# Three reorderings in a fused RWKV-7, attention, mLSTM and Fourier kernel: bonus adds, decay tile reads, first context tiles

## The chip, the core and the metric

The kernel runs as one program on one core of a Trainium2 chip. The metric is the device time of one execution in microseconds; the median of the runs counts. All time rows come from one profiled execution, in which TensorE (PE), its weight loads (PEld), VectorE (DVE), ScalarE (ACT), GpSimd (POOL) and the DMA queues of SyncE (SP) and ScalarE were recorded.

## What is computed

Two blocks of two layers each follow one another over 512 tokens of width 1024, all in float32: an RWKV-7 time mix and an MLP, a forgetting attention and an MLP, then an mLSTM layer (with 256 context tokens) and a Fourier layer. The change touches the first layer's time mix and the inputs of the mLSTM layer. Cut to these:

```python
def rwkv7_time_mix(h, ...):
    xx = token_shift(h) - h
    xr, xw, xk, xv, xa, xg = (h + xx * mu[j] for j in range(6))
    r, k, v = xr @ wr, xk @ wk, xv @ wv
    w_log = -softplus(-(w0 + tanh(xw @ w1) @ w2)) - 0.5      # decay
    a = sigmoid(a0 + (xa @ a1) @ a2)
    g = sigmoid(xg @ g1) @ g2
    ...
    y = wkv7_scan(r, exp(-exp(w_log)), k, v, -kk, kk * a)    # state recurrence, in chunks here
    y = group_norm(y) * ln_w + ln_b
    bonus = sum(r * k * r_k) * v                             # per head
    return ((y + bonus) * g) @ wo

# second block, layer 0
h  = rmsnorm(x, norm_g) * (1 + sc) + sh                      # 512 tokens, x = rms_norm of the first block's result
hc = rmsnorm(ctx, norm_g) * (1 + scc) + shc                  # 256 context tokens
xm, o_pre, z = split(h @ w_in); the same for hc
```

## The kernel before, in words

Activations lie transposed: 128 channels on the partitions, tokens along the free axis, so a tensor of width 1024 is eight tiles (KT = 8). A product in float32 is made from float32r parts: each operand is split into a high part (rounded) and a low part (the rest), and three matmuls (high by high, high by low, low by high) are summed in PSUM. Every engine's program is written out by hand, in a block per stage, and semaphores order the engines; at a block's end all engines meet. The order in which an engine's work is written is the order in which it runs.

**Weights.** Weight blocks of 128x2048 come from HBM through two raw slots (`wraw`, RAW = 2). GpSimd splits each into `whi` and `wlo` (L530, L534), also with two slots (SPL = 2). SP issues a load into a raw slot only when the block that lay there has been split: `load_weights` waits on `w_split`. `split_weights(pool, upto)` splits all blocks before number `upto`; the plan's order around the change is `wr`, `w1a1`, `g1`, `w2`, `wk`, `a2`, `wv`, `g2`, `wo` (four blocks, each two output tiles), then the first MLP.

**Time mix inputs (block at L938).** ACT and DVE make the mixed inputs tile by tile: `keep` (ACT, L1157) and `mixing` (DVE, L1046) make the sum in PSUM, `round_mix` (ACT, L1164) its high part, `mix_low` (DVE, L1052) its low part. `high(n)` does `keep` and `round_mix` n times. PE has three accumulator banks in this block; each product tile is freed by its ACT read (`read_out`, L1176). After `g1` (two tiles, read as `hidg` through a sigmoid) PE makes the eight decay tiles (`w2`), between them a `qk_product` and a `fold_product` (small products for the mLSTM layer, made early), then `wk`, whose input is the mix that `high` finishes here. The eight reads of the decay tiles go to `cum`.

**End of the recurrence and the output projection (block at L1432).** GpSimd splits `g2` and the first block of `wo`, then adds the bonus tiles (`arena[:, 25 + p]`) to the normed tiles `r_sb` (L1638). DVE multiplies each sum with the gate product in PSUM (L1533), ACT rounds it (L1504), DVE makes the low part (L1538), and PE runs the four blocks of `wo` over the eight tiles. Meanwhile modulation vectors for the next stages are made by DVE from 1 MB blocks (`mod_w`, L1525) with a row that ACT puts through Silu; DVE adds each `wo` tile to x (L1550) between such blocks: blocks 4 and 5 behind tile 0, 6 and 7 behind tile 1, and so on. SP's queue in this stage, with the semaphores that each entry waits for:

```order
L480 DMA wraw<-wst 128x2048 [waits w_split] x2
L1457 DMA mod_w_2040<-wcond 128x2048 [waits squares_paired]
L1463 DMA mod_row<-crow 128x1024
L1457 DMA mod_w_2041<-wcond 128x2048 [waits squares_paired]
L1457 DMA mod_w_2042<-wcond 128x2048
L1457 DMA mod_w_2043<-wcond 128x2048
L1457 DMA mod_w_2044<-wcond 128x2048 [waits y_added]
```

The second of the two `wraw` loads (`wo` 2) waits for the split of `wo` 0; `y_added` counts GpSimd's adds, and the last entry needs all eight. The change leaves this queue as it is. Four more `mod_w` blocks and x itself (2 MB) come through ACT's queue.

**mLSTM inputs (block at L2878).** `scale_h` (DVE, L3189) multiplies a tile with its gain and its norm into PSUM, `round_h` (ACT, L3120) adds the shift and rounds, `part_h` (DVE, L3195) makes the low part. Items 0 to 7 are the context tiles, 8 to 15 the latent tiles. `h_run(lo, hi)` does `scale_h` one ahead of `part_h`. The norm of the latents needs a chain of small operations (`root`, `inverse_root`, the mean of squares, a second root); the context's norm is ready when the block begins. PE's first product goes over the context tiles, after `fold_product(14)`; a matmul spread of `stat2[:, 2]` stands in it ahead of the third tile.

Of the kernel before, what the change touches and what calls it, by code (L numbers as in the profile page):

```python
# [26 lines left out]
KT = D // P  # L27
# [354 lines left out]
def program(nc, A, out, plan, vat, cat):  # L382
    ctx = ExitStack()
    with ctx:
        book = Book(nc, ctx)
        PE, AC, VE, GP, SP = book.engines
        sem = book.sem
# [40 lines left out]
        def V(name, i=None, n=1):  # L428
            at, width = vat[name]
            return vec[:, at:at + width] if i is None else vec[:, at + i:at + i + n]  # L430
# [257 lines left out]
        def root(e, rooted, at=7):  # L688
            e.activation(stat[:, 0], ps[:, at, :4], ACT.Sqrt, bias=C("epsn"), scale=1.0 / D).then_inc(*rooted.inc())  # L689
# [248 lines left out]
        with nc.Block() as block:  # L938
# [207 lines left out]
            def _(act):  # L1146
# [20 lines left out]
                def high(n):  # L1167
                    for _ in range(n):
                        if parts_made[0] < len(mixes):
                            keep()  # L1170
                        round_mix()

                def read_out(dst, func, bias=0.0, rows=slice(0, P)):
                    b = bank()
                    act.wait_ge(*AC.need(acc_ready))
                    act.activation(dst, ps[rows, b], func, bias=bias).then_inc(*AC.up(acc_free[b]))  # L1176
# [44 lines left out]
                high(4)  # L1221
                hidden_half(1, ACT.Copy)
                act.wait_ge(*hid_ready.at(2))
                for n in range(2):
                    high(3)
                    hidden(hidg[:, n], ACT.Sigmoid, sgh[:, n])
                high(2)

                def root_lengths():

# [1 line left out]
                    act.activation(kk_len[:], ps[:, 7], ACT.Sqrt).then_inc(*kk_rooted.inc())  # L1232
                for g in range(KT):
                    read_out(cum[:, g], ACT.Sigmoid, V("w0", g))
                    if g == 3:
                        qk_read_out(act, 0, 7)
                    elif g == 6:
                        fold_read_out(act, 0, 7)
# [193 lines left out]
        with nc.Block() as block:  # L1432
# [183 lines left out]
            @block.gpsimd  # L1616
            def _(pool):
                def stepped(o):
                    o.then_inc(*inverse_step.inc())
                    pool.wait_ge(*inverse_step.at(inverse_step.made))  # L1620
                for hf in HALVES:
                    pool.wait_ge(*blk_in.at(16 * (hf + 1)))
                    for s in range(1, 31):
                        n = 31 - s
                        part = tmp[:, :s * n].rearrange("p (i j) -> p i j", j=n)
                        row = tt[:, s:s + 1, s + 1:].broadcast_to([P, s, n])
                        col = tt[:, 0:s, s:s + 1].broadcast_to([P, s, n])
                        stepped(pool.tensor_tensor(part, row, col, ALU.mult))
                        stepped(pool.tensor_tensor(tt[:, 0:s, s + 1:], tt[:, 0:s, s + 1:], part, ALU.add))
                    stepped(pool.memset(tt.rearrange("p s t -> p (s t)")[:, 0::33], 1.0))  # L1630
                    pool.tensor_copy(tn, tt.rearrange("p s t -> p t s")).then_inc(*inverted.inc())
                pool.wait_ge(*corrected_by.at(nth["ER", 3, 1][1]))
                pool.memset(yrows[:].bitcast(F32), 0.0).then_inc(*y_cleared.inc())
                split_weights(pool, firsts["wo"][1] + 1)
                for p in range(KT):
                    pool.wait_ge(*vb_shifted.at(p + 1))
                    pool.wait_ge(*by_dve.at(nth["SP", p][1]))
                    pool.tensor_tensor(r_sb[:, p], r_sb[:, p], arena[:, 25 + p], ALU.add).then_inc(*y_added.inc())  # L1638
                project_pool(pool)
# [1238 lines left out]
        with nc.Block() as block:  # L2878
# [194 lines left out]
            def _(act):  # L3073
# [43 lines left out]
                def round_h(n):  # L3117
                    src, gain, norm, shift, k, part, width = h_of(n)
                    act.wait_ge(*scaled.at(n + 1))
                    act.activation(h2h[:, k, part], ps[:, 4 + n % 2, :width], ACT.Identity, bias=shift).then_inc(*rounded.inc())  # L3120
                root(act, rooted)
                act.wait_ge(*mean_made.at(2))
                act.activation(stat2[:, 1], ps[:, 7, 8:12], ACT.Sqrt, bias=C("epsn")).then_inc(*rooted2.inc())
                fold_read_out(act, 14, 2)
                for n in range(KT + 3):
                    round_h(n)
                first_context(0)
                for n in range(KT + 3, 2 * KT):
# [55 lines left out]
            def _(dve):  # L3184
# [13 lines left out]
                def h_run(lo, hi):  # L3198
# [2 lines left out]
                        if n > lo:  # L3201
                            part_h(n - 1)
                    part_h(hi - 1)
                dve.memset(gacc[:], 0.0).then_inc(*VE.up(sem("dve")))
                inverse_root(dve, rooted, inverted)
                dve.wait_ge(*inverted.at(1))
                dve.scalar_tensor_tensor(ps[:, 7, 8:12], ps[:, 7, 4:8], 1.0 / D, stat[:, 1], ALU.mult, ALU.mult).then_inc(*mean_made.inc())
                dve.wait_ge(*mean_made.at(1))
                dve.tensor_tensor(ps[:, 7, 8:12], ps[:, 7, 8:12], stat[:, 1], ALU.mult).then_inc(*mean_made.inc())
                dve.tensor_copy(stat2[:, 0], stat[:, 1]).then_inc(*VE.up(sem("dve")))  # L3210
                h_run(0, 2)
                dve.wait_ge(*rooted2.at(1))
                dve.reciprocal(ps[:, 7, 12:16], stat2[:, 1]).then_inc(*gain_made.inc())
                dve.wait_ge(*gain_made.at(1))
                dve.tensor_tensor(stat2[:, 2], ps[:, 7, 12:16], stat[:, 1], ALU.mult).then_inc(*inverted2.inc())
                h_run(2, KT)
                dve.wait_ge(*spread2.at(1))
                h_run(KT, 2 * KT)
                chain = sem("dve")
                dve.wait_ge(*VE.last())  # L3220

# [909 lines left out]
```

## Time and profile before

| | us |
|---|---|
| median of 3 runs | 2545.86 |
| lowest and highest | 2544.88, 2550.26 |
| the profiled execution | 2549.13 |
| its span | 2547.3 |
| PE busy in it | 2452.7 (96%) |
| GpSimd, DVE, ACT busy | 1536.1, 1245.2, 743.6 |

The span is the time from the first to the last recorded instruction; 1.8 us lie around it. A row of the order of time shows start, duration, engine, line, operation, output and inputs; the square bracket gives the engine's idle time just before and what ended it.

### The profile page before, as it was taken

How to read it: one execution, taken by the hardware profiler on the slowest of the kernel's cores; microseconds unless marked ns; L12 is line 12 of the kernel's file. 1: busy time of each engine (PE TensorE's matmuls, PEld its weight loads, DVE VectorE, ACT ScalarE, POOL GpSimd, SP SyncE). 2: the span in 40 equal slices, each digit the busy share in tenths (PEclk: the TensorE clock that was granted, in tenths of full speed). 3: DMA queues.
4: the chain of work that ended last, by engine and by line, in shares of the span. 5: the costliest groups of instructions: out<-in, count | busy, mean ns of one | idle time of the engine just before them, and what ended most of it. 6: DMA issues, size and time to landing. Idle time of an engine off the chain costs nothing. (4 is left out here: it accounts for less than half of the span.)

```text
span 2547.3 us, 36273 instructions
## 1 busy us (share of the span) xinstructions
PE 2452.7 (96%) x14664; PEld 1925.6 (76%) x14664; DVE 1245.2 (49%) x1849; ACT 743.6 (29%) x1439; POOL 1536.1 (60%) x784
## 2 busy tenths in 40 slices
PE   5999988999999999999999999999999999999998
PEld 4777766788888777667888877888775478787886
DVE  7647257775562244454444437877485643121112
ACT  5744423331120212543311212333324431111210
POOL 6874717677777776016988873533262067754774
PEclk9999999999999999999999999999999999999999
DMA  7322436566652222104656522323334273311221
GB/s 276 108 83 80 121 97 264 211 243 231 231 215 93 99 90 99 40 18 142 228 206 229 214 100 95 117 116 116 151 138 147 102 303 126 114 66 67 83 99 66
DMA packets 90334, 358.28 MB, mean 141 GB/s; under 512 B 27337, under 2 KB 41289, under 8 KB 52946
## 3 DMA queue, kind: packets, MB, share of 16 engines
q1 hardware_dynamic: 65712, 229.79, 24.9%
q10 hardware_dynamic: 24482, 126.50, 13.1%
q8 instruction: 103, 1.69, 0.3%
q14 instruction: 37, 0.30, 0.0%
HBM read 317.18 MB, written 39.06 MB: 140 GB/s over the span
## 5 line engine op out<-in xcount | busy, mean ns | idle before, releaser
L530 POOL TENSOR_TENSOR whi<-wraw,con_sb 128x512 fp32r<-128x512 f32 (+1 forms) x305 | 622.0, 2059 | 826.8 <-PE ps L586 606.5
L534 POOL TENSOR_TENSOR wlo<-wraw,whi 128x512 fp32r<-128x512 f32 (+1 forms) x305 | 796.4, 2632 | 12.9
L586 PE MATMUL ps<-hh,whi 128*128 128x512 f32 x936 | 365.7, 391 | 0.0
L586 PE MATMUL ps<-hh,wlo 128*128 128x512 f32 x936 | 364.2, 389 | 0.0
L586 PE MATMUL ps<-hl,whi 128*128 128x512 f32 x936 | 364.2, 389 | 0.0
L586 PEld LDWEIGHTS ps<-hh,whi 128*128 128x128 f32 x936 | 175.7, 188 | 41.0 <-issue 4.3
L586 PEld LDWEIGHTS ps<-hh,wlo 128*128 128x128 f32 x936 | 175.7, 188 | 36.7
L586 PEld LDWEIGHTS ps<-hl,whi 128*128 128x128 f32 x936 | 175.7, 188 | 35.9
L586 PE MATMUL ps<-midh,whi 128*128 128x512 f32 x512 | 199.7, 390 | 0.0
L586 PE MATMUL ps<-midh,wlo 128*128 128x512 f32 x512 | 199.2, 389 | 0.0
L586 PE MATMUL ps<-midl,whi 128*128 128x512 f32 x512 | 199.2, 389 | 0.0
L2373 DVE TENSOR_TENSOR midl<-rsq,midh 128x512 fp32r<-128x512 f32 x64 | 110.6, 1729 | 153.8 <-ACT midh L2330 153.8
L586 PE MATMUL ps<-h2h,whi 128*128 128x512 f32 (+1 forms) x464 | 173.6, 374 | 0.8 <-ACT hb L3635 0.7
L586 PE MATMUL ps<-h2l,whi 128*128 128x512 f32 (+1 forms) x464 | 171.3, 369 | 0.0
L586 PE MATMUL ps<-h2h,wlo 128*128 128x512 f32 (+1 forms) x464 | 171.1, 369 | 0.0
L2216 DVE SCALAR_TENSOR_TENSOR cond_w<-cond_w,ps 128x1024 f32<-128x1024 f32 x136 | 159.9, 1211 | 0.0
L2324 ACT ACTIVATE relu<-ps 128x512 f32<-128x512 f32 x64 | 38.3, 599 | 381.4 <-PE ps L586 364.9
L2379 DVE SCALAR_TENSOR_TENSOR x<-ps,mod,x 128x512 f32<-128x512 f32 x64 | 48.0, 750 | 189.1 <-PE ps L586 189.1
L586 PEld LDWEIGHTS ps<-midh,whi 128*128 128x128 f32 x512 | 96.1, 188 | 20.9 <-issue 1.1
L586 PEld LDWEIGHTS ps<-midh,wlo 128*128 128x128 f32 x512 | 96.1, 188 | 20.1
L586 PEld LDWEIGHTS ps<-midl,whi 128*128 128x128 f32 x512 | 96.1, 188 | 19.7
L3240 DVE SCALAR_TENSOR_TENSOR ps<-xm,vec_sb,ps 128x441 f32<-128x441 f32 (+3 forms) x160 | 105.1, 657 | 5.2
(518 smaller groups left out, 4618.5 us busy)
## 6 DMA issues: line engine op xcount, KB each, us to landing
wraw<-wst SPq DMA_DIRECT2D x162, 1024.0 KB, 4.8
cond_w<-wcond ACTq DMA_DIRECT2D x68, 1024.0 KB, 4.8
first_w<-wcond SPq DMA_DIRECT2D x8, 1024.0 KB, 14.0
mod_w<-wcond SPq DMA_DIRECT2D x8, 1024.0 KB, 13.4
d_v<-key_and_query ACTq DMA_DIRECT2D x4, 1536.0 KB, 5.4
d_s<-ssb ACTq DMA_DIRECT2D x4, 1536.0 KB, 5.2
sld<-d_s SPq DMA_DIRECT2D x4, 1536.0 KB, 6.3
vld<-d_v SPq DMA_DIRECT2D x16, 384.0 KB, 3.5
```

The lines of the kernel that those rows point to most:

```text
L530: o = pool.tensor_tensor(whi[:, s, c], wraw[:, f, c], C("zero").broadcast_to([P, width]), ALU.add)
L534: o = pool.tensor_tensor(wlo[:, s, c], wraw[:, f, c], whi[:, s, c].bitcast(F32), ALU.subtract)
L586: o = e.matmul(ps[:, b, :nt], w[:, k, mc], x[:, k0 + k, t0:t0 + nt], start=first and k == 0 and j == 0, stop=final and k == nk - 1 and j == 2)
L2216: o = dve.scalar_tensor_tensor(cond_w[n % 2][:, m], cond_w[n % 2][:, m], 1.0, row_at[r], ALU.mult, ALU.mult, accum_out=cond_to[layer][2 * ...
L2324: act.activation(relu[:, n % 4], ps[:, b], ACT.Relu).then_inc(*AC.up(acc_free[b]))
L2373: dve.tensor_tensor(midl[n // KT % 2][:, n % KT], rsq[:, n % 4], midh[n // KT % 2][:, n % KT].bitcast(F32), ALU.subtract).then_inc(*mid_lo ...
L2379: dve.scalar_tensor_tensor(x_sb[:, m], ps[:, b], mod[layer][:, 40 + m:41 + m], x_sb[:, m], ALU.mult, ALU.add).then_inc(*VE.up(acc_free[b]))
L3240: dve.scalar_tensor_tensor(dst, src, w(kh, kw), dst, ALU.mult, ALU.add).then_inc(*VE.up(chain))
```

## The change

Three places are written in another order. In the block at L938 ACT no longer makes three mix tiles between the two `hidg` reads; it reads both, makes one mix tile, and then makes one more behind each of the `cum` reads 0, 1, 3 and 5. In the block at L1432 GpSimd adds the first four bonus tiles ahead of the split of `wo`'s first block and the last four behind it. In the block at L2878 the first two context tiles are scaled, rounded and parted before the second root, the clearing of `gacc` moves behind the last tile, and the copy of the inverse root into `stat2[:, 0]`, which a later stage reads, becomes a second reciprocal of `stat[:, 0]` between the context and the latent tiles.

```diff
                 act.wait_ge(*hid_ready.at(2))
+                high(3)
                 for n in range(2):
-                    high(3)
                     hidden(hidg[:, n], ACT.Sigmoid, sgh[:, n])
-                high(2)
+                high(1)
...
                 for g in range(KT):
                     read_out(cum[:, g], ACT.Sigmoid, V("w0", g))
+                    if g in (0, 1, 3, 5):
+                        high(1)
...
-                split_weights(pool, firsts["wo"][1] + 1)
                 for p in range(KT):
+                    if p % 4 == 0:
+                        split_weights(pool, firsts["wo"][1] + p // 4)
                     pool.wait_ge(*vb_shifted.at(p + 1))
                     pool.wait_ge(*by_dve.at(nth["SP", p][1]))
                     pool.tensor_tensor(r_sb[:, p], r_sb[:, p], arena[:, 25 + p], ALU.add).then_inc(*y_added.inc())
...
                 root(act, rooted)
+                round_h(0)
+                round_h(1)
                 act.wait_ge(*mean_made.at(2))
...
-                for n in range(KT + 3):
+                for n in range(2, KT + 3):
                     round_h(n)
...
-                dve.memset(gacc[:], 0.0).then_inc(*VE.up(sem("dve")))
+                scale_h(0)
+                scale_h(1)
                 inverse_root(dve, rooted, inverted)
...
-                dve.tensor_copy(stat2[:, 0], stat[:, 1]).then_inc(*VE.up(sem("dve")))
-                h_run(0, 2)
+                part_h(0)
+                part_h(1)
...
                 h_run(2, KT)
+                dve.reciprocal(stat2[:, 0], stat[:, 0]).then_inc(*VE.up(sem("dve")))
                 dve.wait_ge(*spread2.at(1))
                 h_run(KT, 2 * KT)
+                dve.memset(gacc[:], 0.0).then_inc(*VE.up(sem("dve")))
```

On ACT, in the block of the time mix inputs, from the second `hidg` read on, before (`hpad` to `ps` is `keep`, `mixhb` is the rounded mix):

```order
L1176 ACTIVATE hidg<-ps 128x512
L1181 ACTIVATE sgh<-hidg 128x512
L1157 ACTIVATE ps<-hpad,small_sb 128x512
L1164 ACTIVATE mixhb<-ps 128x512
L1157 ACTIVATE ps<-hpad,small_sb 128x512
L1164 ACTIVATE mixhb<-ps 128x512
L1176 ACTIVATE cum<-ps,vec_sb 128x512 x4
L791 ACTIVATE qk_gate_w<-qk_gate_w 128x128
L795 ACTIVATE qk_out<-ps 128x512
L797 DMA d_qk<-qk_out 128x512
L1176 ACTIVATE cum<-ps,vec_sb 128x512 x3
```

and now, from the second `sgh` on:

```order
L1157 ACTIVATE ps<-hpad,small_sb 128x512
L1164 ACTIVATE mixhb<-ps 128x512
L1176 ACTIVATE cum<-ps,vec_sb 128x512 x2
L1157 ACTIVATE ps<-hpad,small_sb 128x512
L1164 ACTIVATE mixhb<-ps 128x512
L791 ACTIVATE qk_gate_w<-qk_gate_w 128x128
L795 ACTIVATE qk_out<-ps 128x512
L797 DMA d_qk<-qk_out 128x512
L1176 ACTIVATE cum<-ps,vec_sb 128x512 x2
L1157 ACTIVATE ps<-hpad,small_sb 128x512
L1164 ACTIVATE mixhb<-ps 128x512
L1176 ACTIVATE cum<-ps,vec_sb 128x512
```

The last piece begins with the pair behind the second `cum` read: two reads and two pairs of the new run stand ahead of it. The seventh read is now the single one at the end, with a pair in front of it.

On GpSimd, in the block of the recurrence's end, before, from the split of `g2` on:

```order
L530 TENSOR_TENSOR whi<-wraw,con_sb 128x2048 [waits w_loaded0]
L534 TENSOR_TENSOR wlo<-wraw,whi 128x2048 [waits w_high]
L530 TENSOR_TENSOR whi<-wraw,con_sb 128x2048 [waits w_loaded1]
L534 TENSOR_TENSOR wlo<-wraw,whi 128x2048 [waits w_high]
L1638 TENSOR_TENSOR arena_all<-arena_all 128x512 [waits squares_paired,bonus_shifted] x8
```

and now:

```order
L530 TENSOR_TENSOR whi<-wraw,con_sb 128x2048 [waits w_loaded0]
L534 TENSOR_TENSOR wlo<-wraw,whi 128x2048 [waits w_high]
L1641 TENSOR_TENSOR arena_all<-arena_all 128x512 [waits squares_paired,bonus_shifted] x4
L530 TENSOR_TENSOR whi<-wraw,con_sb 128x2048 [waits w_loaded1]
L534 TENSOR_TENSOR wlo<-wraw,whi 128x2048 [waits w_high]
L1641 TENSOR_TENSOR arena_all<-arena_all 128x512 [waits squares_paired,bonus_shifted] x4
```

Four adds moved ahead of the second split, which is that of `wo` 0.

On DVE, at the start of the block of the mLSTM inputs, before:

```order
L3204 MEMSET gacc 128x768
L693 RECIPROCAL stat<-stat 128x4
L3207 SCALAR_TENSOR_TENSOR ps<-ps,stat 128x4
L3209 TENSOR_TENSOR ps<-ps,stat 128x4
L3210 COPY stat<-stat 128x4
L3189 SCALAR_TENSOR_TENSOR ps<-ctx_sb,coef,ps 128x256 x2
L3195 SCALAR_TENSOR_TENSOR h2l<-ps,ada,h2h 128x256 x2
```

and now:

```order
L3194 SCALAR_TENSOR_TENSOR ps<-ctx_sb,coef,ps 128x256 x2
L693 RECIPROCAL stat<-stat 128x4
L3213 SCALAR_TENSOR_TENSOR ps<-ps,stat 128x4
L3215 TENSOR_TENSOR ps<-ps,stat 128x4
L3200 SCALAR_TENSOR_TENSOR h2l<-ps,ada,h2h 128x256 x2
```

The two scales stand first, and neither the clearing nor the copy is ahead of the first low halves.

## Rows read from the trace of the kernel before

**Rows 1.** Waits of PE: line, releaser, us in total, times, longest.

```profile
PE ps L2988 <- DVE h2l L3195: 4.2, 1, 4.2
...
PE ps L1659 <- DVE arena_all L2120: 3.6, 1, 3.6
...
PE ps L586 <- ACT cum L1176: 2.6, 1, 2.6
```

**Rows 2.** ACT in order of time, time mix inputs: start, duration, instruction.

```profile
109.12 0.68 ACT L1157 ACTIVATE ps<-hpad,small_sb 128x512 f32<-128x512 f32 x1
...
112.57 0.59 ACT L1176 ACTIVATE hidg<-ps 128x512 f32<-128x512 f32 x1
...
113.73 0.68 ACT L1157 ACTIVATE ps<-hpad,small_sb 128x512 f32<-128x512 f32 x1
...
115.91 2.49 ACT L1176 ACTIVATE cum<-ps,vec_sb 128x512 f32<-128x512 f32 x4
...
120.81 0.69 ACT L1176 ACTIVATE cum<-ps,vec_sb 128x512 f32<-128x512 f32 x1
```

**Rows 3.** PE in order of time, start of `wk`.

```profile
121.75 0.47 PE L618 MATMUL ps<-mixhb,whi 128*128 128x512 f32 x1 [0.29 <-ACT cum L1176]
```

**Rows 4.** GpSimd in order of time, end of the recurrence and output projection.

```profile
403.36 4.59 POOL L534 TENSOR_TENSOR wlo<-wraw,whi 128x2048 fp32r<-128x2048 f32 x1
407.91 9.93 POOL L1638 TENSOR_TENSOR arena_all<-arena_all 128x512 f32<-128x512 f32 x8
...
443.63 3.60 POOL L530 TENSOR_TENSOR whi<-wraw,con_sb 128x2048 fp32r<-128x2048 f32 x1 [3.09 <-DMA wraw<-wst]
```

**Rows 5.** DVE in order of time, the same stage.

```profile
409.27 0.70 DVE L1533 TENSOR_TENSOR ps<-ps,arena_all 128x512 f32<-128x512 f32 x1 [3.88 <-POOL arena_all L1638]
...
450.93 1.22 DVE L1525 SCALAR_TENSOR_TENSOR mod_w<-mod_w,ps 128x1024 f32<-128x1024 f32 x1 [0.99 <-DMA mod_w<-wcond]
...
466.50 0.74 DVE L1550 SCALAR_TENSOR_TENSOR x<-ps,mod,x 128x512 f32<-128x512 f32 x1
```

**Rows 6.** PE in order of time, first and last matmul of `wo`.

```profile
420.74 0.48 PE L618 MATMUL ps<-hh,whi 128*128 128x512 f32 x1
...
464.17 0.40 PE L586 MATMUL ps<-hh,wlo 128*128 128x512 f32 x1
```

**Rows 7.** SP's queue in order of time, the same stage.

```profile
407.98 0.33 SPq L480 DMA_DIRECT2D wraw<-wst  x1
...
408.82 0.43 SPq L1463 DMA_DIRECT2D mod_row<-crow  x1
```

**Rows 8.** Stretches: us, busy by engine (instructions), TensorE clock, DMA share, GB/s.

```profile
405.00:408.00 3.00, 2.16 (x10) 1.46 (x8) 0.36 (x2) 0.00 (x0) 3.00 (x2) 1.00 0.00 0
...
411.00:414.00 3.00, 1.85 (x4) 1.18 (x5) 3.00 (x6) 1.20 (x2) 3.00 (x3) 0.50 1.02 426
...
453.00:456.00 3.00, 3.00 (x14) 2.47 (x14) 3.00 (x7) 0.60 (x1) 2.01 (x1) 1.00 0.94 355
```

**Rows 9.** DVE in order of time, start of the mLSTM inputs.

```profile
1548.79 0.70 DVE L3204 MEMSET gacc<- 128x768 f32 x1 [5.86 <-PEq L2179]
1549.41 0.12 DVE L693 RECIPROCAL stat<-stat 128x4 f32<-128x4 f32 x1
...
1549.84 2.02 DVE L3210 COPY stat<-stat 128x4 f32<-128x4 f32 x1
1551.77 0.87 DVE L3189 SCALAR_TENSOR_TENSOR ps<-ctx_sb,coef,ps 128x256 f32<-128x256 f32 x2
```

**Rows 10.** GpSimd at the same place.

```profile
1548.23 3.60 POOL L530 TENSOR_TENSOR whi<-wraw,con_sb 128x2048 fp32r<-128x2048 f32 x1 [9.78 <-POOLq L2179]
```

**Rows 11.** PE at the same place: its first context matmul.

```profile
1553.43 0.55 PE L2988 MATMUL ps<-h2h,whi 128*128 128x256 f32 x1 [4.20 <-DVE h2l L3195]
```

**Rows 12.** Stretch without PE work at that place, columns as in rows 8.

```profile
1549.30:1551.00 1.70, 0.00 (x0) 0.00 (x0) 1.63 (x5) 0.52 (x3) 1.70 (x1) 0.50 1.07 448
```

**Rows 13.** DMA issues from 370 to 480: count, KB each, us to landing.

```profile
x<-xT ACTq DMA_DIRECT2D x1, 2048.0 KB, 12.1
```

## The prediction, made before the changed kernel was run

> **What bounds the kernel now.** I read the PE waits of the whole span first, then the three stages that the diff touches, engine by engine. TensorE is busy for nearly the whole span, so almost any other engine may be slower without cost; what counts is where PE itself waits. In the list of its waits each edit has its entry: 4.2 us for the first low half of the mLSTM inputs, 3.6 us for a DVE product that stands behind GpSimd's bonus adds, and 2.6 us for the reads of the decay tiles [rows 1]. Together that is 10.4 us, about the most that the change could give by what it aims at. The question in each stage is what is late next.
>
> **Part A, decay tiles between mixes.** ACT reads eight `cum` tiles out of three PSUM banks, and beforehand makes the last mix tiles of `wk`'s input, each a scale and a rounding. In the old order two such pairs fill 113.73 to 115.91, 1.09 us each, and only then come four reads in 2.49 us [rows 2]; PE meanwhile sits without a bank. The new order reads one tile after each of four pairs. But ACT has little slack to win: from 109.12, the end of the first `sgh`, to the seventh `cum` read at 120.81 it runs nearly without pause [rows 2], and the edit only permutes that work. I add it up in the new order from 109.12: `hidg` and `sgh` 1.16 (112.57 to 113.73), a pair 1.09, read 0.6, pair 1.09, read 0.6, pair 1.09, two reads 1.2, pair 1.09, then the gate scaling, `qk_out` and its DMA issue with 1.2 between the fourth and the fifth read, two reads 1.2, the last pair 1.09. That makes 120.5, and 0.15 to 0.2 more because the second read must wait for its matmuls. So the seventh read starts at 120.7 instead of 120.81. It is the read for which `wk` waits (PE goes on at 121.75, [rows 3]), and it has a pair more in front of it now. PE's wait of 2.6 us ahead of the fourth tile goes, and about as much comes back at `fold_product`, which needs `qk_out`, and at `wk`. Part A: -0.1 us. Its bounds are +0.5 (a DVE mix late by half a pair) and -1.1 (the pair ahead of the seventh read costs nothing).
>
> **Part B, adds ahead of the block.** GpSimd splits `g2`, then block 0 of `wo` until 407.95, and only then adds the bonus to eight tiles in 9.93 us, 1.24 each [rows 4]. DVE waits 3.88 us for the first add [rows 5]. Now four adds come ahead of `wo` 0. The intended gain, step by step: DVE's first product starts at 405.4, when its own work ends, instead of 409.27. The last four adds keep their times to within 0.1 us, since GpSimd's order changes without a gap. `wo` begins when six tiles are rounded and parted: the sixth add ends at 415.4, behind it stand two products and two low halves of 0.6 to 0.7 us, so `wo` starts at about 418.2, where it was 420.74 [rows 6]. That is 2.5 us.
>
> What is late next is not on PE. The split of `wo` 0 now ends four adds later, 4 x 1.24 = 5.0 us, at 412.9. SP loads `wo` 2 into the same raw slot and waits for that split: it issued at 407.98, right behind the split's end, and behind it in SP's order stand the loads of the modulation weights and of their row (408.82) [rows 7]. All of them move by 5.0 us. Before, the DMA engines stood idle from 405 to 408; from 411 to 456 they were full, in fifteen stretches of 3 us with shares of 0.94 and more, of which the first and the last stand here [rows 8]. A burst that is full from end to end and begins 5.0 us later ends 5.0 us later, and its end is on the path. DVE's last wait for modulation weights, 0.99 us, ends at 450.93, and its last add to x, at 466.50, follows from there without another DMA wait [rows 5]; PE's last `wo` matmul was at 464.17 already [rows 6]. GpSimd too waits 3.09 us for raw block 3 of `wo`, at 443.63; its split takes 3.60 + 4.59 us, to 451.8 [rows 4], and PE, at 10.9 us a block, wants it at 453.5. That cover is 1.7 us, and with PE 2.5 us early it is gone.
>
> With everything in the burst 5.0 us later, block 3 lands at 448.6, is split at 456.8, and PE ends `wo` at 467.7; DVE's last add comes at 471.5, so DVE's end decides. The row that ACT's Silu needs is issued at 413.8, and the last two tiles of `wo`'s input are rounded behind that Silu; PE reaches the seventh tile at 418.2 + 6 x 1.36 = 426.4, so the row has 12 us. A wait there would eat from the 2.5 us, which the later end hides anyway. Part B is +5.0 us. Lower bound +2.5: the one block in the burst that nobody waits for, 1 MB of the first MLP weights, 2.5 us at 426 GB/s [rows 8], would have to be the only one delayed at the end. The upper bound, +11, is the second rival. The next stage begins with the norm of x, which needs the last add, so I see nothing that takes the delay back.
>
> **Part C, context tiles first.** At 1548.79 DVE clears `gacc` (0.70 us), computes three small statistics, copies 128x4 elements in 2.02 us, and only at 1551.77 scales the first context tile [rows 9]. The reciprocal of the same size took 0.12 us; the copy ends at 1551.86, 0.03 us after GpSimd's split instruction of 3.60 us, which began at 1548.23 [rows 10]. The new order scales two tiles first and puts a second reciprocal, much later, in the copy's place; the first one ran in 0.12 us beside that GpSimd instruction. The scale moves from 1551.77 to 1548.79, -2.98; the statistics, which took from 1549.49 to 1549.84, now stand between the scales and the low halves and give back 0.3. PE starts at 1550.7, not at 1553.43 [rows 11]. TensorE's granted clock fell to 0.50, the 1.2 GHz level, as soon as PE stopped [rows 12], so I let the new start run at that level as long as the old one did, and the whole first block shifts. The clearing of `gacc` falls behind DVE's last tile, where DVE waits for PE anyway. Part C: -2.7 us; bounds -3.0 (the statistics are hidden by ACT's rounding) and 0 (the wait for GpSimd turns up at another DVE operation).
>
> The Trainium skill, in "SBUF — State Buffer", section "SBUF: two separate sides", has the port pair that GpSimd and DVE share as an exclusive lock, which on DVE's side a copy between SBUF tiles takes, or an operation with two SBUF inputs. The scales and the statistics have at most one, so by that the wait can't move to them, and it weighs against the zero end of part C.
>
> **The sum.** -0.1 + 5.0 - 2.7 = +2.2 us. The profiled execution took 2549.13 us (span 2547.3 and 1.8 around it) and would take 2551.3. It lay 3.3 us above the median of 2545.86; by the median I get 2548.1, and predict 2548.0.
>
> **Rivals.** (1) The late loads find cover, and part B pays what it is meant to. It needs the modulation weights to land in time for DVE although they start 5 us later. For it: DVE waited for few of them. Against it: that wait was the DMA's, in a burst without a gap. Then -0.1 - 2.5 - 2.7 = -5.3: 2540.6. (2) Slower than before: SP's queue is starved. The 5 us of backlog (2.1 MB) stands on SP's queue alone, and ACT's queue, with x and the last weights, takes half of the engines or more from 423 on: x, 2048 KB, landed 12.1 us after its issue [rows 13], where 426 GB/s alone would take 5. At half the rate the backlog takes 10 us, block 3 lands at 453.6, is split at 461.8, and PE ends at 472.7: part B +6.3, the sum +3.5, 2549.4. At a third it takes 15 us, and part B +11, the sum +8.4, 2554.3. PE decides instead of DVE as soon as block 3 lands after 452.4, and the whole is slower by more than the bound below once it lands after 455. (3) Part C gives nothing, with part B as forecast: +4.9, 2550.8.
>
> The Trainium skill, "DMA: Bandwidth & Descriptors", section "Queues, rings and completion order", says that each DMA engine takes turns among the queues that have work, packet by packet. By that neither queue is starved, and rival 2 stops at its half rate, 2549.4.
>
> **How the numbers follow.** Forecast (part B between +2.5 and +6.3) 0.62, rival 1 0.14, rival 2 beyond that 0.14, rival 3 0.10. The forecast's own range is 2545.5 to 2549.5. For 8 in 10 I go down to 2541, just short of rival 1, and up to 2553 for most of rival 2 and the spread of the runs shown (5.4 us from lowest to highest). A change under 0.2%, 5.1 us, can hardly be told from none: 2540.8 to 2551.0. The forecast lies wholly within; rival 1 lies on the lower edge (0.11 beyond it), rivals 2 and 3 around the upper one (0.19 beyond).
>
> **What would show it.** Part B: GpSimd's adds in two groups of four, the split of `wo` 0 ending near 412.9, SP's next load at 413, `wo` starting near 418, DVE's last add to x near 471, and longer waits for DMA in DVE, or PE waiting for the split at block 3 of `wo`. If that add comes at 464 instead, rival 1 is right. Part C: PE's first context matmul 1.5 us after the last fold instead of 4.2, no DVE instruction of 2 us, half clock at its start. Part A: no wait of 2.6 us at `cum`, one of about 1.9 us at `fold_product`, `wk` at the same time within 0.5 us. The forecast is wrong if the DMA burst of the first projection isn't what sets that stage's end.

## The result, and the profile of the changed kernel

| | us |
|---|---|
| kernel before, median of 20 runs | 2548.95 (2544.72 to 2552.70) |
| changed kernel, median of 20 runs | 2551.80 (2548.27 to 2556.72) |
| ratio, 95% interval | 1.0015 [1.0008, 1.0022] |
| profiled execution after: whole, span | 2555.11, 2553.3 |

The change costs 2.9 us by the medians and 3.8 us [2.0, 5.6] by the ratio (the means of the twenty runs lie 3.9 us apart). The order of time shows it part by part; the lines behind the touched places have moved by two or three in the code (L1533 is L1535, L2988 is L2991).

**Part B, PE.** First PE in the changed kernel, from the first matmul of `wo` on, then the same end in the kernel before, where only [rows 6] has been shown:

```profile
416.41 0.47 PE L618 MATMUL ps<-hh,whi 128*128 128x512 f32 x1
...
458.48 0.79 PE L586 MATMUL ps<-hh,whi 128*128 128x512 f32 x1 [9.15 <-POOL wlo L534]
459.07 0.63 PE L586 MATMUL ps<-hl,whi 128*128 128x512 f32 x1
...
471.62 0.40 PE L586 MATMUL ps<-hh,wlo 128*128 128x512 f32 x1
471.86 3.60 PE L764 MATMUL ps<-key_and_query 128*128 128x512 f32 x8
475.29 1.84 PE L1417 MATMUL ps<-con_sb,sq 128*128 128x1 f32 x16
477.60 0.64 PE L777 MATMUL ps<-key_and_query,qk_gate_w 128*32 128x128 f32 x16 [0.47 <-PEq L1434]
...
479.78 3.60 PE L764 MATMUL ps<-key_and_query 128*128 128x512 f32 x8
482.82 0.79 PE L618 MATMUL ps<-hh,whi 128*128 128x512 f32 x1
```

```profile
464.40 3.60 PE L764 MATMUL ps<-key_and_query 128*128 128x512 f32 x8
467.84 1.84 PE L1415 MATMUL ps<-con_sb,sq 128*128 128x1 f32 x16
470.15 0.72 PE L777 MATMUL ps<-key_and_query,qk_gate_w 128*32 128x128 f32 x16 [0.47 <-PEq L1432]
...
472.75 5.92 PE L764 MATMUL ps<-key_and_query 128*128 128x512 f32 x8
478.11 0.79 PE L618 MATMUL ps<-hh,whi 128*128 128x512 f32 x1
```

PE stands still for 9.15 us ahead of `wo`'s block 3 and then runs its matmuls 0.43 us apart, not 0.23. Behind `wo` the two kernels are alike: eight products, the sums of squares, the fold at L777. Only the second eight products differ, 5.92 us before and 3.60 after.

**Part B, GpSimd, SP and DVE** in the changed kernel, in order of time, one fence for each engine:

```profile
397.75 5.05 POOL L1641 TENSOR_TENSOR arena_all<-arena_all 128x512 f32<-128x512 f32 x4
402.77 3.59 POOL L530 TENSOR_TENSOR whi<-wraw,con_sb 128x2048 fp32r<-128x2048 f32 x1
406.44 4.58 POOL L534 TENSOR_TENSOR wlo<-wraw,whi 128x2048 fp32r<-128x2048 f32 x1
410.96 5.05 POOL L1641 TENSOR_TENSOR arena_all<-arena_all 128x512 f32<-128x512 f32 x4
...
431.56 4.63 POOL L534 TENSOR_TENSOR wlo<-wraw,whi 128x2048 fp32r<-128x2048 f32 x1
450.22 3.60 POOL L530 TENSOR_TENSOR whi<-wraw,con_sb 128x2048 fp32r<-128x2048 f32 x1 [14.03 <-DMA wraw<-wst]
453.90 4.52 POOL L534 TENSOR_TENSOR wlo<-wraw,whi 128x2048 fp32r<-128x2048 f32 x1
...
463.03 4.61 POOL L534 TENSOR_TENSOR wlo<-wraw,whi 128x2048 fp32r<-128x2048 f32 x1
```

```profile
411.04 0.33 SPq L480 DMA_DIRECT2D wraw<-wst  x1
411.41 0.43 SPq L1459 DMA_DIRECT2D mod_w<-wcond  x1
411.88 0.43 SPq L1465 DMA_DIRECT2D mod_row<-crow  x1
...
425.53 0.35 SPq L480 DMA_DIRECT2D wraw<-wst  x1
```

```profile
404.24 0.70 DVE L1535 TENSOR_TENSOR ps<-ps,arena_all 128x512 f32<-128x512 f32 x1
...
422.63 1.29 DVE L1540 TENSOR_TENSOR hl<-ps,hh 128x512 fp32r<-128x512 f32 x2 [5.81 <-ACT hh L1506]
...
433.08 3.13 DVE L1546 SCALAR_TENSOR_TENSOR mod<-mod,vec_sb 128x8 f32<-128x8 f32 x1
...
464.57 3.10 DVE L1560 TENSOR_TENSOR mod<-mod,vec_sb 128x16 f32<-128x16 f32 x1
...
472.06 0.75 DVE L1552 SCALAR_TENSOR_TENSOR x<-ps,mod,x 128x512 f32<-128x512 f32 x1
```

The adds come in two groups of four, DVE's first product no longer waits (3.88 us in [rows 5]), and SP's loads go out behind the later split, at 411.04 where they went out at 407.98 [rows 7]. The load of block 3 is issued at 425.53, and GpSimd waits 14.03 us for it, in [rows 4] 3.09.

**Stretches of part B** (start and end, PE, PEld, DVE, ACT and POOL busy, PEclk, DMA share, GB/s), to be held against [rows 8]:

```profile
405.00:408.00 3.00, 1.42 (x6) 0.60 (x4) 2.50 (x4) 1.17 (x2) 2.92 (x2) 1.00 0.00 0
408.00:411.00 3.00, 2.74 (x8) 2.16 (x9) 3.00 (x6) 1.00 (x2) 3.00 (x2) 0.65 0.00 0
...
453.00:456.00 3.00, 0.00 (x0) 0.00 (x0) 2.16 (x3) 0.00 (x0) 2.92 (x2) 0.55 1.01 429
456.00:459.00 3.00, 0.52 (x1) 0.50 (x2) 3.00 (x7) 0.60 (x1) 2.42 (x1) 0.50 0.26 109
459.00:462.00 3.00, 3.00 (x8) 2.30 (x7) 3.00 (x7) 0.00 (x0) 2.65 (x1) 0.50 0.76 262
```

The DMA engines now stand idle until 411, and while PE waits its granted clock falls to 0.50, the 1.2 GHz level.

**Parts A and C** in the changed kernel: PE around the decay tiles, then DVE and PE at the first context tiles:

```profile
115.57 0.50 PE L586 MATMUL ps<-hidh,whi 128*128 128x512 f32 x1 [0.38 <-ACT cum L1176]
...
118.02 0.65 PE L777 MATMUL ps<-key_and_query,qk_gate_w 128*32 128x128 f32 x16 [1.49 <-ACT qk_out L795]
118.59 0.64 PE L586 MATMUL ps<-hidh,whi 128*128 128x512 f32 x1
...
121.68 0.72 PE L618 MATMUL ps<-mixhb,whi 128*128 128x512 f32 x1 [0.31 <-DVE mixlb L1052]
```

```profile
1557.24 0.88 DVE L3194 SCALAR_TENSOR_TENSOR ps<-ctx_sb,coef,ps 128x256 f32<-128x256 f32 x2 [5.99 <-PEq L2182]
1558.03 0.17 DVE L693 RECIPROCAL stat<-stat 128x4 f32<-128x4 f32 x1
...
1558.52 0.87 DVE L3200 SCALAR_TENSOR_TENSOR h2l<-ps,ada,h2h 128x256 fp32r<-128x256 f32 x2
```

```profile
1556.88 1.08 PE L777 MATMUL ps<-key_and_query,qk_gate_w 128*32 128x128 f32 x16 [0.30 <-PEq L2182]
1559.14 0.55 PE L2991 MATMUL ps<-h2h,whi 128*128 128x256 f32 x1 [0.61 <-DVE h2l L3200]
```

`wk` starts at 121.68 (121.75 in [rows 3]). The first context matmul comes 2.26 us behind the start of the last fold; before it was 5.18, from the fold of the kernel before to 1553.43 [rows 11]:

```profile
1548.25 0.64 PE L777 MATMUL ps<-key_and_query,qk_gate_w 128*32 128x128 f32 x16 [0.30 <-PEq L2179]
```

**One scale for all kernels.** Up to the first matmul over `y_rows` (the last products of the recurrence) the profiled executions differ by up to 6.5 us (392.65 to 399.19, before 396.43, after 395.22), and between the first MLP matmul and the mLSTM inputs by up to 4.9, with and without each part. So the table counts part B's stage from that first `y_rows` matmul, in us; the numbers are differences of rows like those above. "Fold" is the row at L777 behind `wo`, "MLP" the first matmul of the MLP behind it; e1 to e12 are the experiments of the next section.

| kernel | `wo` starts | block 3's split starts | PE waits for it | last `wo` matmul | fold | MLP | ratio to before, 95% interval |
|---|---|---|---|---|---|---|---|
| before | 24.31 | 47.20 | 0 | 67.74 | 73.72 | 81.68 | |
| after | 21.19 | 55.00 | 9.15 | 76.40 | 82.38 | 87.60 | 1.0015 [1.0008, 1.0022] |
| e1, B alone | 21.47 | 55.02 | 8.88 | 76.22 | 82.20 | 87.42 | 1.0024 [1.0016, 1.0033] |
| e2, A and C | 25.53 | 47.98 | 0 | 68.96 | 74.97 | 81.85 | 0.9985 [0.9975, 0.9995] |
| e3, all and loads first | 21.90 | 44.33 | 0 | 65.31 | 71.29 | 76.51 | 0.9960 [0.9948, 0.9973] |
| e4, loads first alone | 24.28 | 46.73 | 0 | 67.71 | 73.69 | 81.66 | 1.0001 [0.9992, 1.0010] |
| e5, four behind | 21.43 | 51.38 | 5.32 | 72.75 | 78.76 | 83.95 | 0.9998 [0.9989, 1.0008] |
| e8, two adds ahead | 22.89 | 52.34 | 4.80 | 72.73 | 78.71 | 85.62 | 1.0000 [0.9991, 1.0010] |
| e9, six, loads first | 24.81 | 49.91 | 0 | 70.88 | 76.87 | 83.60 | 0.9994 [0.9985, 1.0003] |
| e10, B, loads first | 21.65 | 44.07 | 0 | 65.05 | 71.03 | 77.93 | 0.9983 [0.9973, 0.9992] |
| e11, loads late alone | 25.12 | 55.16 | 5.35 | 77.04 | 83.02 | 89.14 | 1.0040 [1.0025, 1.0055] |

### The profile page after: what moved, and what is told of

Its sections match the earlier page's. It is cut to its first block and busy times, and to the rows that moved or that the text cites. A ratio compares the mean times of both kernels' runs of the same rounds, so it can differ in the third digit from the quotient of the medians.

```text
span 2553.3 us, 36273 instructions
## 1 busy us (share of the span) xinstructions
PE 2458.5 (96%) x14664; PEld 1926.2 (75%) x14664; DVE 1249.4 (49%) x1849; ACT 742.4 (29%) x1439; POOL 1537.2 (60%) x784
```

## The experiments

**Each part for itself.** Part B alone on the kernel before:

```diff
-                split_weights(pool, firsts["wo"][1] + 1)
                 for p in range(KT):
+                    if p % 4 == 0:
+                        split_weights(pool, firsts["wo"][1] + p // 4)
```

> Part B alone on the kernel before. Theory (the four adds ahead of the split delay the DMA burst; the load of block 3 of wo shares the engines with ACT's queue and lands late, PE stands about 9 us for its split): B costs what the changed kernel lost plus what part C gave, 3.8 + 2.9 = 6.7 us, ratio about 1.0026; PE's wait at block 3 of wo is there again, 7 to 10 us. Rival 1 (the size of the forecast, the burst moves by 5.0 us and DVE's last add decides): +5.0 us, ratio 1.0020. Rival 2 (part C gave nothing): +3.8 us, ratio 1.0015.

Measured: 1.0024, +6.1 us [4.1, 8.4]. PE's wait is there again in the same length, and the stage is 5.7 us longer to the MLP. The rival by which part C gave nothing (1.0015) falls just outside the interval; the interval alone does not separate 6.7 from 5.0 us, the wait of 8.88 us does.

The changed kernel with part B taken back:

```diff
                 for p in range(KT):
-                    if p % 4 == 0:
-                        split_weights(pool, firsts["wo"][1] + p // 4)
...
+                split_weights(pool, firsts["wo"][1] + 1)
```

> The changed kernel with GpSimd's order of before: parts A and C only. Theory: part A about 0, part C -2.9 us as the first context matmul after the last fold shows; ratio 0.9989. If part C gave nothing: 1.0000. If part A costs something by the half clock after PE's wait for qk_out: 0.9989 plus up to 0.0004.

Measured: 0.9985, -3.8 us [-6.4, -1.3]. PE's first context matmul stands at 2.26 us behind the fold, as in the changed kernel. Parts A and C gain about what part C was meant to.

Part A alone on the kernel before:

```diff
+                high(3)
                 for n in range(2):
-                    high(3)
                     hidden(hidg[:, n], ACT.Sigmoid, sgh[:, n])
-                high(2)
+                high(1)
...
                     read_out(cum[:, g], ACT.Sigmoid, V("w0", g))
+                    if g in (0, 1, 3, 5):
+                        high(1)
```

> Part A alone on the kernel before. In the profiles so far, the first matmul of wk stands at 121.53 to 121.69 us in the seven kernels with part A, and at 121.72, 121.75, 121.76 and 121.76 us in four of the six without it; in the other two TensorE's clock fell behind the 2.56 us wait and wk stood at 122.96 and 123.76. Theory (ACT's order is only permuted): wk at 121.5 to 121.7, ratio 0.9993 to 1.0003, that is no change to be measured. Rival (the half clock behind the new wait for qk_out, 118 to 121.4 us, costs something later): ratio 1.0005 or more.

Measured: 0.9998 [0.9988, 1.0008], `wk` at 121.74. No change that can be measured. The half clock behind the new wait costs nothing at `wk`: in the four profiles with part A in which the clock stayed up there (e3, e5, e8, e9), PE waits 1.25 to 1.27 us for DVE's low half of the mix instead, and `wk` starts at 121.53 to 121.57.

**The cause of part B's loss.** The same loads in another order: in the changed kernel SP issues modulation weights 1 to 4 and their row ahead of raw block 2 of `wo`, so that only that block waits for the split.

```diff
                 for n in (2, 3, 4):
                     load_cond(sp, n)
+                load_weights(sp, ahead(*rwkv_inputs)[0] + 1)
                 sp.wait_ge(*y_added.at(KT))
...
-                load_weights(sp, ahead(*rwkv_inputs)[0] + 1)
+                load_weights(sp, ahead(*rwkv_inputs)[0])
                 project_sync(sp)
```

> The changed kernel with SP's order of loads altered: modulation weights 1 to 4 and their row are issued ahead of raw block 2 of wo, so they don't wait for the split that the four adds delay; they fill the idle DMA stretch from 402 to 411 us. Theory (the late burst is the whole cost of part B): block 3 of wo lands before PE wants it, PE's 9.1 us wait goes, B pays its early start of wo of about 3 us; with part C the ratio to the kernel before is 0.9975 to 0.9985 (-4 to -6 us). Rival (the cost of B sits in DVE, by the two 3.1 us instructions beside GpSimd's splits, or in the half clock, whatever the loads do): PE's wait goes, but the ratio stays above 0.9995.

Measured: 0.9960, -10.2 us [-13.3, -6.9], the fastest kernel of the study. The stretch that stood idle is full (columns as above), and GpSimd waits for PE at block 3, not for a load:

```profile
405.00:408.00 3.00, 1.56 (x7) 1.05 (x6) 3.00 (x6) 1.20 (x2) 2.92 (x2) 1.00 1.03 436
```

```profile
438.02 3.60 POOL L530 TENSOR_TENSOR whi<-wraw,con_sb 128x2048 fp32r<-128x2048 f32 x1 [2.64 <-PE ps L586]
```

Up to the fold the stage is 2.4 us shorter than before, which is part B's early start of `wo`. The rival falls: DVE has 3.21 us at L1547 here too, and it does no harm. The gain is larger than expected, since the products behind the fold run at full clock as well (the MLP starts 5.2 us earlier), and part C's 2.9 come on top: -8.1 by the rows of one profile each.

The new order of loads on the kernel before, without part B (same edit):

> The kernel before with SP's new order of loads alone (modulation weights 1 to 4 and their row ahead of raw block 2 of wo). Before, PE does not wait for any block of wo, and DVE's last add to x and PE's qk products end together; so by the theory the loads alone give little: DVE's last add comes up to 4 us earlier, PE's end of wo stays at 464, ratio 0.9995 to 1.0000. Rival (the end of the burst decided the stage before as well): -3 us or more, ratio 0.9988 or less.

Measured: 1.0001. Loads that come earlier are worth nothing where PE has its block in time. DVE's last add shows more:

```profile
460.79 0.75 DVE L1551 SCALAR_TENSOR_TENSOR x<-ps,mod,x 128x512 f32<-128x512 f32 x1 [2.75 <-PE ps L586]
```

It waits for PE here; in the kernel before it came 2.3 us behind PE's last `wo` matmul (466.50 and 464.17, [rows 5, 6]), and the fold stands at 73.7 in both. So DVE's last add did not set the end in the kernel before.

Part B with SP's loads first, without A and C (the edits of e1 and e3 together):

> The kernel before with part B and SP's loads ahead, without parts A and C. Theory: this pair is worth what the stage showed beside A and C: the fold behind wo 2.4 us earlier than before, the first MLP matmul 5 us earlier where TensorE's clock stays up ahead of it, 2.4 where it falls as before: ratio 0.9980 to 0.9991. Rival (the gain of 10 us beside A and C came from their working together): 0.9995 or more.

Measured: 0.9983, -4.3 us [-6.9, -2.0]: the pair pays by itself.

The suspected cost alone: in the kernel before only SP waits, for the fourth add, and GpSimd's order is untouched.

```diff
                 load_cond(sp, 0)
+                load_weights(sp, ahead(*rwkv_inputs)[0])
+                sp.wait_ge(*y_added.at(4))
                 load_weights(sp, ahead(*rwkv_inputs)[0] + 1)
```

> The kernel before, with GpSimd's order untouched; SP alone waits for the fourth add (about 5 us) ahead of raw block 2 of wo and of the modulation weights behind it. Theory (the late burst is what part B costs; GpSimd's order by itself is harmless): wo starts as before, 24.3 us behind the y_rows matmuls, block 3 of wo begins to be split about 55 to 57 us behind them, PE waits 5 to 8 us for it and runs at half clock behind the wait; the fold is 7 to 10 us later, ratio 1.0024 to 1.0040. Rival (the loss comes from GpSimd's order, by its splits against DVE's instructions): the ratio stays below 1.0010.

Measured: 1.0040, +10.2 us [6.4, 14.0], from four runs. Block 3's split starts at 55.16 and PE waits:

```profile
448.71 3.60 POOL L530 TENSOR_TENSOR whi<-wraw,con_sb 128x2048 fp32r<-128x2048 f32 x1 [10.22 <-DMA wraw<-wst]
```

```profile
456.96 0.79 PE L586 MATMUL ps<-hh,whi 128*128 128x512 f32 x1 [5.35 <-POOL wlo L534]
```

The late burst costs all that part B costs and more, since `wo` does not start earlier here. GpSimd's order by itself is harmless, as e3 and e10 show: with the loads out of its way it gains.

**How the delay grows.** The last four modulation weights on SP's queue behind block 3, no longer on ACT's beside it:

```diff
                 for n in (5, 6, 7):
                     load_cond(sp, n)
+                load_weights(sp, ahead(*rwkv_inputs)[0] + 2)
+                for n in range(8, 12):
+                    load_cond(sp, n)
                 load_weights(sp, ahead(*names)[0])
...
-                for n in range(8, 12):
-                    load_cond(act, n)
```

> The changed kernel, but the last four modulation weights (8 to 11, 4 MB) are loaded by SP behind raw block 3 of wo, no longer by ACT's queue beside it. The bytes and the start of the burst stay. Theory (block 3 shares the engines with ACT's queue, and that makes it late): it lands 7 us or more earlier, PE's wait of 9.1 us at block 3 falls below 2 us. But DVE's last add to x came at 472.06 us in the changed kernel, from which the fold behind it would follow at 475.7 instead of 477.60 even if PE had not waited, so the stage gains 2 to 5 us only: ratio to the kernel before 0.9995 to 1.0008. Rival 1 (PE's wait is the whole loss): ratio 0.998 to 0.9985. Rival 2 (the late start alone sets block 3, its share does not matter): PE's wait stays above 7 us, ratio 1.0015.

Measured: 0.9998, which is in the range expected, but by other steps. Block 3 comes 3.6 us earlier, not 7, and PE still waits 5.32 us. The expectation had left out that ACT's queue also carries the query and key weights of a later product:

```profile
key_and_query<-wkt ACTq DMA_DIRECT2D x1, 1024.0 KB, 17.2
key_and_query<-wqt ACTq DMA_DIRECT2D x1, 256.0 KB, 14.2
```

(the DMA issues of the changed kernel: kilobytes of each, and us from issue to landing). With these, 13 MB stand ahead of or beside block 3: 9.5 MB on SP's queue (blocks 2 and 3, modulation weights 1 to 7, the row) and 3.4 MB on ACT's (x, the two above, 128 KB of gate weights). At 429 GB/s these take 31.5 us from SP's issue; the split starts about 35 us behind it. Taking 4 MB away helped, so the sharing is shown, and the other 3.4 MB remained beside it. DVE's expected part in the end was wrong as well: its last add waits for PE (1.67 us).

Two adds ahead instead of four:

```diff
-                    if p % 4 == 0:
-                        split_weights(pool, firsts["wo"][1] + p // 4)
+                    if p % 2 == 0:
+                        split_weights(pool, firsts["wo"][1] + min(p // 2, 1))
```

> The changed kernel with two adds instead of four ahead of the split of wo's block 0: the burst begins 2.5 us late instead of 5.0. Theory (a delay of the burst reaches block 3 of wo 1.6 to 1.7 times, since from ACT's first load on it gets only a share): from the second group of y_rows matmuls block 3's split begins about 51 us later (47.2 before, 55.0 with four adds), PE waits 4 to 5.5 us for it, and the fold behind the squares comes about 4 us earlier than with four adds: ratio to the kernel before 0.9998 to 1.0006. Rival (any delay beyond PE's cover costs the same, for instance by the clock): the loss of four adds stays, ratio 1.0012 or more. Second rival (the delay is passed on one to one): block 3 at 49.7 us, PE's wait about 3 us.

Measured: 1.0000, and PE waits 4.80 us, as expected (the expectation counts from the first `y_rows` matmul, like the table). SP's load of block 2 goes out at 11.55 us on this scale before, 13.93 with two adds, 15.82 with four and 16.10 in e11. The delays of 2.38, 4.27 and 4.55 us put block 3's split 5.14, 7.80 and 7.96 us later, 2.2, 1.8 and 1.7 times as much. One to one is excluded. The factors are no exact measure of the share, since ACT's first load moves too: it goes out at 24.34 us on this scale before, 23.28 with two adds, 25.84 with four and 25.15 in e11.

Six adds ahead, with the loads first:

```diff
-                    if p % 4 == 0:
-                        split_weights(pool, firsts["wo"][1] + p // 4)
+                    if p % 6 == 0:
+                        split_weights(pool, firsts["wo"][1] + p // 6)
```

> The changed kernel with SP's loads ahead of raw block 2 of wo, and six adds instead of four ahead of the split of wo's block 0. Theory (with the loads out of the way only the start of wo counts): DVE no longer waits 1.27 us for the fifth add, PE not 0.91 us for a low half; the split of block 0 ends 2.5 us later, at about 412.7, still ahead of wo's start at 415.6. wo starts 0.5 to 1.5 us earlier than with four adds and early loads, ratio to the kernel before 0.9953 to 0.9962. Rival (block 0 or block 2, both 2.5 us later, are late for PE): the same or slower than with four, 0.9960 to 0.9975.

Measured: 0.9994, 9 us worse than with four; neither theory nor rival saw it. GpSimd's fifth add needs a DVE product that is written behind the first gate product:

```profile
408.47 2.54 POOL L1642 TENSOR_TENSOR arena_all<-arena_all 128x512 f32<-128x512 f32 x2 [3.35 <-DVE arena_all L2124]
410.96 3.60 POOL L530 TENSOR_TENSOR whi<-wraw,con_sb 128x2048 fp32r<-128x2048 f32 x1
```

The split and the last two adds queue behind that wait. `wo` starts 2.9 us later than in e3, behind a wait of PE of 3.56 us for a low half, and at half clock (0.50 from 422 to 425), which makes `wo` itself 2.7 us longer. Four is the most that can go ahead without a wait.

**Part C's two causes.** The copy replaced, and nothing moved; then the changed order, with the copy kept in the new place:

```diff
-                dve.tensor_copy(stat2[:, 0], stat[:, 1]).then_inc(*VE.up(sem("dve")))
+                dve.reciprocal(stat2[:, 0], stat[:, 0]).then_inc(*VE.up(sem("dve")))
```

> The kernel before with the one copy of 128x4 in the mLSTM inputs (2.02 us) replaced by a reciprocal with one operand, at the same place. Theory: the copy stood for GpSimd's first split instruction to end; the reciprocal takes 0.2 us, the scales follow at once, and the first context matmul comes 1.8 to 1.9 us earlier after the fold (5.18 us before, so 3.3), the rest of part C's 2.9 us being the clearing of gacc and the order. Rival (the wait passes to DVE's next instruction, the first scale): 5.0 to 5.2 us stay. The time is about 2 us lower, which one run does not show.

```profile
1552.17 0.17 DVE L3210 RECIPROCAL stat<-stat 128x4 f32<-128x4 f32 x1
1552.25 0.85 DVE L3189 SCALAR_TENSOR_TENSOR ps<-ctx_sb,coef,ps 128x256 f32<-128x256 f32 x2
```

Measured: the first context matmul 3.31 us behind the fold, 1.87 less than before.

```diff
-                dve.reciprocal(stat2[:, 0], stat[:, 0]).then_inc(*VE.up(sem("dve")))
+                dve.tensor_copy(stat2[:, 0], stat[:, 1]).then_inc(*VE.up(sem("dve")))
```

> The changed kernel with the copy kept in the place of the second reciprocal, behind the context tiles, where GpSimd's two split instructions have ended (1565.15 us against 1565.30 for the reciprocal). Theory (the copy's 2 us were a wait for GpSimd, not its own work): it takes 0.2 us there, and the first context matmul comes 2.26 us after the fold, as in the changed kernel. Rival (this copy takes 2 us anywhere): an instruction of 2 us there, and PE waits that much longer for the first latent tile.

```profile
1558.17 4.57 POOL L534 TENSOR_TENSOR wlo<-wraw,whi 128x2048 fp32r<-128x2048 f32 x1
```

```profile
1562.93 0.16 DVE L3223 COPY stat<-stat 128x4 f32<-128x4 f32 x1
```

Measured: 0.16 us for the copy, 0.2 us behind the end of GpSimd's second instruction, and the matmul 2.26 us behind the fold, as in the changed kernel. So the copy's 2.02 us were a wait for GpSimd. Of part C's 2.9 us, 1.9 are the copy and 1.0 the order with the clearing of `gacc`.

## Why the prediction was right, and where its steps were not

The forecast was +2.2 us and 2548.0; measured were +2.9 us and 2551.8. Of the 3.8 us between the two times, 3.1 lie in the base: three runs had the kernel before at 2545.86, twenty have it at 2548.95.

**Part A** is right: `wk` moved by -0.07 us against -0.1, PE's wait of 2.56 us is gone and one of 1.49 stands at `fold_product`, where 1.9 was said. That the clock would fall there (matmuls 0.43 us apart behind it) was not foreseen; it cost nothing, as told under e12.

**Part C** is right in size and place: 2.92 us against 2.7, so rival 3 is out. PE's wait ahead of the first context matmul, said to fall from 4.2 us to 1.5, is 0.61 in the changed kernel, where the last fold itself ran slower (1.08 us, before 0.64), and 1.27 or 1.28 in the six other profiles with part C. The statistics gave back 0.26 (the low half begins 1.28 us behind the scale, before 1.02), as said; the scale itself gained 0.2 more, since DVE begins it 0.36 us behind the start of the fold where the clearing of `gacc` had begun after 0.54. The Trainium skill, "SBUF — State Buffer", section "SBUF: two separate sides", has the shared port pair held for the whole instruction; the trace agrees, in e6 and e7 as said, and in the changed kernel's two rows of 3.13 and 3.10 us, which have two SBUF inputs and end at 436.21 and 467.67 us, within 0.03 us of the ends of GpSimd's splits that begin at 431.56 and 463.03.

**Part B** came out near its +5.0 (5.9 to the MLP in the profile, 6.1 [4.1, 8.4] alone), but the step "DVE's last add comes at 471.5, so DVE's end decides" is wrong. What decides is PE. From the last `wo` matmul to the fold there are 5.98 us in the kernel before and after, and 5.98 to 6.01 in every kernel of the table, whether DVE's last add comes 2.3 us behind that matmul or 0.4. In the changed kernel the add starts 0.04 us behind the end of that matmul (471.62 + 0.40), so it followed PE. The eight products between them (3.60 us, L764) cover the add; the prediction had looked at PE's last `wo` matmul and not at what PE does behind it. The threshold of rival 2 ("as soon as block 3 lands after 452.4") falls with it: block 3's split started 7.80 us later on the stage's scale, that is at 451.4 in the times of before, and PE decided. Rival 2's mechanism is what happened: it had block 3 10 us later at half rate, the forecast 5.0, and 7.80 were measured.

Its smaller steps held within 2.3 us. On the clock of before (add 1.2, by the first `y_rows` matmul) the split of block 0 ends at 412.2, SP's next load goes out at 412.3, `wo` starts at 417.6 and DVE's last add comes at 473.3; said were 412.9, 413, 418 and 471. The row for the Silu landed late, so that DVE stood 5.81 us at 422.63, but PE did not wait for that tile.

The true sum up to the fold is worked out from the table: `wo` starts 3.1 us earlier (2.5 were said, and the chain to it is right: 404.24, 416.41), PE waits 9.15, and from its start to its last matmul `wo` takes 55.21 us where it took 43.43, which leaves 2.63 for the half clock behind the wait. That is +8.66. Behind the fold 2.74 come back, since the eight products ahead of the MLP happened to run at full clock: +5.92. So two unpriced clock terms, 2.63 and 2.74 us, nearly cancelled, and that the total is closer than its steps is luck.

The factor is where "everything in the burst 5.0 us later" was too kind. From ACT's first load on (421.06, x) SP's queue gets only a share of the engines: from 428 to 450 us of the changed kernel it moved 5.28 MB in 724 packets and ACT's queue 4.03 MB in 717. Each microsecond that it loses before that costs about two afterwards. The Trainium skill, "DMA: Bandwidth & Descriptors", section "Queues, rings and completion order", has each DMA engine take turns among the queues that have work. The trace agrees, with almost as many packets from one as from the other. By that, an estimate of SP's share is half, and of the factor 2; measured are 57% of the bytes and factors of 1.7 to 2.2.

Rival 1 did not come true by itself; e3 shows what it needed, the loads out of the way. The intended gain was real, and the queue behind the moved split had hidden it.

Parts and whole fit: 0 for A, +5.9 for B and -2.9 for C give +3.0 against 3.8 [2.0, 5.6]. The profiled spans differ by more, +6.0: the rest lies ahead of the stage (-1.2), between the MLP and the mLSTM inputs (+3.9) and behind them (+0.3). Between the MLP and the mLSTM inputs no part was changed, and the thirteen other profiles there scatter by 4.7 us.

## What to carry to other kernels

When work is put ahead of an instruction that frees a buffer, look at the DMA queue behind that buffer's next load first: here the cost of a move on GpSimd sat in loads that had nothing to do with it, and issuing them ahead of the blocked one turned +6 us into -4 (e1, e10). A delay of one queue grows once a second queue shares the engines, so price it with its share and not one to one. And before saying which engine ends a stage, follow the critical engine past its last matmul: what it does next decides how late the others may be.

## What the runs showed of the hardware

- TensorE's clock falls in some waits and not in others that look alike. Behind the 2.56 us wait at the decay tiles it stayed at full speed in four of the six profiles without part A and fell in two, which put `wk` at 122.96 (e1) and 123.76 (e6, which was 0.72 us late ahead of the wait already) instead of 121.75. With part A, eight profiles have `wk` at 121.53 to 121.74, although the clock fell behind the wait of 1.5 us for `qk_out` in four of them, the changed kernel among these. Behind PE's waits of 4.8 to 9.15 us for block 3 it always fell, for 1.6 to 3.1 us of loss (from `wo`'s length in the table, less 43.43 and the wait).
- The eight products ahead of the first MLP matmul took 3.60 us at full clock in the changed kernel and 5.92 in the kernel before, after nearly the same sequence of work. From the fold to the MLP there are 5.2 to 8.0 us. What sets the level there stays open; such a place scatters by up to 2.8 us whatever is changed.
- Two tiny DVE instructions with two SBUF inputs each last to the end of a GpSimd split that they meet. On 128x8 and 128x16 elements they took 3.13 and 3.10 us in the changed kernel, 0.17 and 0.68 at the same lines before. In the fourteen profiles they ran 28 times: six times the first took 0.17 us, beginning while no split ran, and the 22 others took 0.31 to 4.29 us and ended 0.01 to 0.04 us behind the end of a split instruction.
